# Order of the router's last tile on the tensor engine: logits first, then table, key and count products

## What was changed

The calls between the last tile's transposes and its logits, and the order in `router`, are changed. Before: two key products, table of tiles 0 and 1, logits, count of the tiles ahead, table of tile 2, four key products, count inside, two key products, table of tile 3. After: logits, count of the tiles ahead, table of tiles 0 to 2, two key products, count inside, two key products, table of tile 3, and the four key products that stood ahead now stand behind it. No operation is added or removed, and no tensor or transfer changes its size.

```
             turn_raw(name, eng, y0, TT - 1)
             share_tile(name, eng, j0, TT - 1, buf)
             place_tile(name, eng, l, TT - 2)
-            key_products(name, key_q, 0, keys, range(2, 4))
-            table_begin(name, eng, l)
             route_tile(name, eng, l, j0, TT - 1)
...
-        def table_begin(name, eng, l):
...
         def router(name, eng, l):
             w = first_keys_w(name)
...
             if name == "pe":
                 open_bank(eng, until=(table_ready, l + 1))
...
                 open_bank(eng, "dve")
                 count_q = count[("pe", "bank")] - 1
                 count_before(eng, l, TT - 1, bank_of(count_q))
-                table_tile(eng, l, TT - 2, bank_of(table_q))
+                for t in range(TT - 1):
+                    table_tile(eng, l, t, bank_of(table_q))
...
-            key_products(name, at["first_keys"], 0, w, range(4, KC))
-            key_read(name, eng, l, 0, 0, at["first_keys"], counted=False)
-            key_q = key_open(name, 0)
+            key_products(name, first_q, 0, w, range(2, 4))
             count_f = take(name, "full")
             if name == "pe":
                 count_inside(eng, l, TT - 1, bank_of(count_q))
             if name == "dve":
                 place(eng, l, TT - 1, bank_of(count_q), count_f)
-            key_products(name, key_q, 1, w, range(2))
+            key_products(name, first_q, 0, w, range(4, 6))
             table_f = take(name, "full")
             if name == "pe":
                 table_tile(eng, l, TT - 1, bank_of(table_q)).then_inc(bank_full, 1)
...
-            key_products(name, key_q, 1, w, range(2, KC))
+            key_products(name, first_q, 0, w, range(6, KC))
+            key_read(name, eng, l, 0, 0, first_q, counted=False)
+            key_q = key_open(name, 0)
+            key_products(name, key_q, 1, w, range(KC))
             key_read(name, eng, l, 0, 1, key_q)
```

More of the change, by code:

```diff
@@ L1603, in gate_weights, with router @@
                             gate.unsqueeze(1).to_broadcast([P, 2, TT]), ALU.mult)
-        def table_begin(name, eng, l):
+        def router(name, eng, l):
+            w = first_keys_w(name)
+            first_q = at["first_keys"]
             if name == "pe":
                 open_bank(eng, until=(table_ready, l + 1))
[L1609 to L1619, removed]
+                table_q = count[("pe", "bank")] - 1
                 open_bank(eng, "dve")
@@ L1622, in router @@
                 count_before(eng, l, TT - 1, bank_of(count_q))
-                table_tile(eng, l, TT - 2, bank_of(table_q))
-            else:
[L1625 to L1628, removed]
+                for t in range(TT - 1):
+                    table_tile(eng, l, t, bank_of(table_q))
+            else:
+                table_q, count_q = take(name, "bank"), take(name, "bank")
+            key_products(name, first_q, 0, w, range(2, 4))
             count_f = take(name, "full")
```

## What the kernel has to compute

```
x = x + y @ w_out[l]
x = x + hier_moe(rms_norm(x, ffn_norm[l]), ...)

def hier_moe(x, ...):
    g_sel   = top_k(x @ w_group + b_group, 1)              # one of 4 groups
    e_local = top_k(e_logits[g_sel] + e_bias, 2)           # two of its 8 experts
    weights = g_gate * e_w                                 # per token and choice
    # tokens are put in blocks by expert; each block: silu(xi @ w1[e]) * (xi @ w3[e]) @ w2[e]
```

## Baseline

| | us |
|---|---|
| median of 3 runs | 2943.52 |
| lowest and highest of them | 2942.08, 2946.53 |
| the profiled execution, its own time | 2939.72 |
| its span, first to last instruction | 2937.9 |

### Profiler output for the unedited kernel

One profiled execution on the slowest core, in us unless ns is written; L12 is line 12 of the kernel. 1 busy time (PEld: TensorE's weight loads), 2 busy tenths in 40 slices (PEclk: granted clock), 3 DMA queues, 4 the chain that ended last, 5 costly groups with the idle time before them and its releaser, 6 DMA issues.

```text
span 2937.9 us, 32164 instructions
## 1 busy us (share of the span) xinstructions
PE 2819.7 (96%) x12444; PEld 1898.3 (65%) x12444; DVE 1111.5 (38%) x2252; ACT 662.8 (23%) x1512; POOL 511.3 (17%) x785
## 2 busy tenths in 40 slices
PE   8999999799999987999999999999999999999998
PEld 4565543255655432685566688888686575788887
DVE  4543311154433111445432333354446432333354
ACT  3333110133331101105422211101206512211100
POOL 3101111131111111113200022201114410122201
PEclk9999999999999999999999999999999999999999
DMA  3206799821158998320021222222220121222222
GB/s 134 75 29 251 295 425 424 367 110 56 46 241 330 424 424 358 143 86 30 29 79 37 79 91 89 72 79 94 86 87 29 34 82 33 82 87 86 72 87 86
DMA packets 106579, 422.13 MB, mean 144 GB/s; under 512 B 10096, under 2 KB 14320, under 8 KB 91440
## 3 DMA queue, kind: packets, MB, share of 16 engines
q1 hardware_dynamic: 93104, 387.01, 33.9%
q0 software_dynamic: 12736, 30.84, 2.8%
q10 hardware_dynamic: 576, 2.10, 0.2%
HBM read 408.63 MB, written 27.26 MB: 148 GB/s over the span
## 4 chain that ended last, share of the span: by engine, by line
PE 77%; issue 9%; DMA 7%; DVE 2%; ACT 2%; POOL 1%; POOLq 1%; DVEq 0%; SPq 0%; ACTq 0%
PE ps L2536 35%; DMA ring_feat<-in_w 6%; PE ps L1773 6%; PE ps L2769 5%; PE ps L431 5%; PE ps L1112 3%; PE ps L2742 3%; PE ps L1814 3%; PE ps L2643 2%; PE ps L2789 2%; PE ps L3103 2%; PE ps L1339 2%; PE ps L2247 1%; PE ps L2265 1%; PE ps L2083 1%
## 5 line engine op out<-in xcount | busy, mean ns | idle before, releaser
L431 PE MATMUL ps<-ring_feat 128*128 128x512 f32 (+2 forms) x704 | 275.4, 546 | 4.9 <-DMA ring_feat<-in_w_lat 2.8
L2536 PE MATMUL ps<-ring_feat 128*128 128x256 f32 x1216 | 276.9, 379 | 0.8 <-ACT big L287 0.8
L2536 PE MATMUL ps<-big 128*128 128x256 f32 x1200 | 268.1, 379 | 0.0
L2536 PEld LDWEIGHTS ps<-ring_feat 128*128 128x128 f32 x1216 | 231.2, 190 | 33.1 <-issue 2.1
L2536 PEld LDWEIGHTS ps<-big 128*128 128x128 f32 x1200 | 228.3, 190 | 30.7
L431 PEld LDWEIGHTS ps<-ring_feat 128*128 128x128 f32 x704 | 133.0, 192 | 130.8 <-issue 93.8
L2769 PE MATMUL ps<-ring_feat 128*128 128x512 f32 x320 | 139.4, 593 | 0.7 <-ACT ring_feat L2167 0.7
L2536 PE MATMUL ps<-tmp 128*128 128x256 f32 x576 | 128.2, 379 | 0.0
L2536 PE MATMUL ps<-ring_feat,tmp 128*128 128x256 f32 x544 | 126.6, 379 | 0.0
L2536 PEld LDWEIGHTS ps<-tmp 128*128 128x128 f32 x576 | 109.6, 190 | 14.8
L1112 PE MATMUL ps<-ring_feat 128*128 128x512 f32 x256 | 114.7, 600 | 0.0
(11 more groups left out here) (497 smaller groups left out, 4630.8 us busy)
## 6 DMA issues: line engine op xcount, KB each, us to landing
big<-in_w SPq DMA_DIRECT2D x36, 2048.0 KB, 22.6
ring_feat<-in_w SPq DMA_DIRECT2D x36, 2048.0 KB, 29.2
ring_feat<-in_w_gate_up SPq DMA_DIRECT2D x22, 2048.0 KB, 8.0
ring_feat<-in_w_mix_in SPq DMA_DIRECT2D x12, 2048.0 KB, 8.2
e_spare<-in_w SPq DMA_DIRECT2D x12, 1792.0 KB, 25.7
par<-in_w SPq DMA_DIRECT2D x12, 1536.0 KB, 23.7
ring_feat<-in_w_down SPq DMA_DIRECT2D x12, 1536.0 KB, 6.7
tmp<-in_w_mem_kv SPq DMA_DIRECT2D x6, 2048.0 KB, 25.3
```

The costliest lines, as they stand in the source:

```text
L431: yield T.matmul(bank, lhs(k), rhs(k), start=k == 0, stop=k == n - 1)
L2536: m = T.matmul(to, lhs[:, j, :], rhs[:, j, :], start=start and j == 0, stop=stop and j == chunks - 1)
```

## Expected

The start of each layer's first `turn_rows`, released by the gather, was taken to restart the bounding weight stream. Layer 0 +0.6 and layer 1 +1.7 make +2.3 us on the 2943.5 median: 2945.8; 8-in-10 range 2941 to 2949.

## Measured

The edit hardly moved the run time (+0.25%).

The changed kernel takes 2948.19 us (median of 14 runs, 2945.11 to 2956.24); the kernel before, timed beside it, 2940.3 us (14 runs, 2937.08 to 2946.86). The ratio is 1.0025, 95% interval 1.0018 to 1.0033: some 7.4 us slower (0.0025 of 2940), 5.3 to 9.7. The forecast was 2945.8 and +2.3 us. The way and the range hold, but the size was forecast at a third of what came, and "slower by over 0.2%", where the ratio ended, had been given 0.06, against 0.91 for no difference. The profiled execution of the changed kernel took 2945.11 us, the shortest of its 14, and 5.4 more than that of before.

A forecast was written before the change was run, and what follows sets the result against it.

The forecast's parts named there:

- What bounds the kernel: Each layer's first `turn_rows` restarts the experts' weight stream, so its start moving by d moves the layer's end by d.
- The change on TensorE: Layer 1, ahead of `turn_rows`: same work, two new waits of 0.5 us together; with the gather unmoved, 0.2 us later.
- a wait of 0.3 us ahead of the logits: Layer 1: TensorE waits 0.3 us for VectorE's copy of the transposes, which key products had covered; logits start at 889.0.
- the last table 1.4 us earlier: Sign in the profile after: the table of tile 3 starts 1.4 us earlier than its 896.74 in layer 1.
- What moves with the logits: Router: FEAT's 2 MB load issued 1.3 us earlier, beside tile 3's store, which takes 9.0 us; together +2.3 us, chance 0.45.
- The row of `mem_kv`: Profile row of another 512 KB GpSimd transfer, in the experts under gapless weight loads: 10.8 us, the store's upper end.
- the rival of full contention: Store takes 10.8 us in both layers: +2.4 in layer 0, +3.5 in layer 1, sum +5.9, 2949.4 us; chance 0.12.
- Neither does a slow clock cost: Ahead of `turn_rows`, both layers: TensorE arrives before the gather, so half clock there costs nothing.
- The rival of the gather that moves with the table: Gather 1.4 us earlier in both layers, 1.7 more where the slow clock goes: -4.5 us, 2939.0; chance 0.05.
- The level: The +2.3 us was put on the median of the timed runs of before, 2943.5, giving 2945.8.

The follow-up runs named there:

- logits-first kernel: The kernel before with only the logits moved ahead of two key products and the table of tiles 0 and 1: 2951.76 us, 1.0033 of before.
- the changed kernel held for the store: The changed kernel with slot FEAT's load held until the store of tile 3 has landed: 2946.09 us, 1.0018 of before.
- the changed kernel with the held load: The changed kernel with slot FEAT's load held until the first gathered rows have landed: 2940.53 us, 0.9996 of before.
- the logits-first order with the held load: The kernel before with logits ahead of two key products and table, and FEAT's load held until the first gathered rows landed: 2939.92 us, 0.9998 of before.
- the kernel before with FEAT held: The kernel before, TensorE's order unchanged, with slot FEAT's load held until the first gathered rows have landed: 2939.25 us, 0.9997 of before.
- the kernel with the table behind: The kernel before with only the eight table products of tiles 0 and 1 moved behind the logits: 2948.21 us, 1.0025 of before.

## Afterwards

### Why the prediction was right or wrong

**What bounds the kernel: right.** The start of the first `turn_rows` in each layer was the quantity to watch. Over ten kernels, time follows the sum of the two distances within about 3 us, in the same order down to the intervals. The experts' length behind it did not move in the changed kernel (244.6 and 244.5 us in layer 0). It moved where TensorE had long stood idle ahead of `turn_rows`: 534.07 + 39.78 - 326.20 = 247.7 us in the logits-first kernel. Of those 3.1 us, 2.5 are the slow clock ahead of the experts' first product, so the first load of the stream is the better mark, as the prediction itself says that it restarts the stream.

**The change on TensorE: right in its steps at full clock, which it did not have.** I had a wait of 0.3 us ahead of the logits; the trace has 0.28, for VectorE's copy (L1239, the L1241 of before), as forecast. The logits were to start at 889.0 - 886.14 = 2.9 us from the first key product; they start at 2.98. That TensorE's work ahead of `turn_rows` stays the same, and that moving key products gains nothing of itself, holds as well: no order gained. The sum shows best in layer 0 of the changed kernel held for the store, where the clock stayed up: a wait of 0.24 us for the choice against my 0.2, and TensorE there at 16.76 us against my 902.9 - 886.14 = 16.8. In the changed kernel itself the key products ahead of the count ran at half clock, so that wait is not seen, and the sign "the last table 1.4 us earlier" did not come: it starts at 11.15 and 10.95 us, against 12.05 and 10.60 before, so 0.9 earlier and 0.35 later.

**What moves with the logits: the right mechanism, mis-sized.** The failed step is the one where I put the store at 9.0 us, between 7.3 and 10.8, "since the loads in the router are only two and run out". That FEAT would be issued earlier, beside the store, was right (1.2 us, where I had 1.3). The store measured 10.6 and 11.0, the price under a full stream. The reason did not hold: with the two loads back to back the stream lasts until about 318 us (DMA share 0.09 from 318 to 320), and the store, issued at 308.85, is done only at 319.4. The row of `mem_kv` was the nearest one and should have been taken whole.

```profile
316.00:318.00 2.00, 2.00 (x7) 1.71 (x8) 0.35 (x2) 0.38 (x1) 0.00 (x0) 0.74 0.88 373
318.00:320.00 2.00, 2.00 (x11) 1.73 (x10) 0.45 (x3) 0.00 (x0) 0.00 (x0) 1.00 0.09 37
```

So it was the rival of full contention that came, with +2.2 and +3.6 where it had +2.4 and +3.5. Its place, price and sum were right; its chance of 0.12 was low for what stood on the nearest row, and 0.06 for slower by over 0.2% followed from that.

**"Neither does a slow clock cost": right by a narrow margin.** I had a fall as no less likely than before. It came in both layers and lasted 6.8 us in each, and put TensorE at 19.3 us, one microsecond ahead of the gather. It cost nothing only because the store was later than I had it. With the store at my 9.0 us, `turn_rows` would have been at 324.0 and 904.4 by the clock of before, 18.9 and 18.3 us, and TensorE at 19.3 would have come last. Even the 3.4 us of before would have done it in layer 1, by my own rows: 902.9 + 1.7 = 904.6, behind my 904.4. The term was put at nothing because it was hidden by a delay whose size I did not know, and I had not worked out its price at twice the length.

**The rival of the gather that moves with the table** had 0.05 and came nowhere: even with FEAT held, when the table does release the gather, TensorE arrives in the changed kernel no earlier than the gather lands.

**The level.** The runs shown of before had a median of 2943.5, the 14 runs 2940.3. The forecast of 2945.8 stands on the first; its distance to the measured 2948.19 hides that the effect was 7.4 and not 2.3.

What stays open: how much the slow clock costs in time. By the profiles the changed kernel with the held load is some 3 us later at its two `turn_rows` than the logits-first order with the held load (36.8 and 33.5), and TensorE's half clock (6.8 and 3.4 us in the one, none in the other) is the main thing that they don't share, but their ratios, 0.9996 and 0.9998, don't tell them apart. A profile is one execution, and how long the clock is low differs between executions of one order (6.8 us in one layer, 3.4 in the other). What makes it fall was not isolated either: with six key products ahead of the count there was no fall ahead of `turn_rows` in the two logits-first kernels, in the kernel before with FEAT held and in layer 1 of before, but one of 3.4 us in layer 0 of before and in both layers of the kernel with the table behind; with two ahead, as in the changed kernel, it was 6.8 us, 3.4 us, or in one layer nothing. Likewise the 7.4 us of time against 5.8 in the profiles: the profile of before has 1.7 us of slow clock in layer 0 that the same order did not have in the run with the held load, which could explain the rest, but I have no distribution of it.

### What to carry to other kernels

When a step is moved, look at whatever waits for it, the transfers first: here a 2 MB load that nobody was in need of was released 1.2 us earlier and took the gap in which a 512 KB store on the critical path had run. Price such a store by the row of one that ran under a full stream, not by a mean. Where TensorE waits for several microseconds, count the slow clock behind the wait as well. If two waits end within a microsecond of each other, take one away at a time in the experiments, and hold a load that isn't urgent behind the transfer that is.

### What the runs showed of the hardware

- Two DMA queues that both had work moved nearly equal numbers of packets (130 and 119 in 6 us), though those of the one carried 1.88 MB and those of the other 0.48, so the queue with the smaller packets got a fifth of the bytes: a 512 KB store takes 5.5 to 7.3 us with a gap between the loads beside it and 9.9 to 11.7 without, and a gather 8.8 in place of 4.3.
- The dependence is steep: with FEAT issued 0.8 us earlier than before, the store was already at 10.5 us.
- TensorE's clock fell to half for 6.8 us, twice the 3.4 of before, in both layers of the changed kernel. It fell behind transposes, counts, logits and table products (16 to 128 columns) with one idle stretch of 0.28 us among them, and during the 6.8 us the engine shows no idle time. In the two logits-first kernels, with six key products ahead of the count, it did not fall while TensorE worked ahead of `turn_rows`.
- Long idle time ahead of `turn_rows` also went with a fall, which then slowed the way to the experts: 6.8 us at half clock where TensorE stood idle for 5.12 us, 3.4 us where it was 2.89, 3.29 and 3.30 us. Behind 1.26 us and less there was none.
